# Issue one modulation-weight load ahead of a feed-forward weight load in a two-block transformer kernel

### Which function is being tuned?

```python
D_MODEL, SEQ, D_FF, N_MOD = 1024, 256, 2816, 6

def swiglu(x, w_gate, w_up, w_down):
    return (jax.nn.silu(x @ w_gate) * (x @ w_up)) @ w_down

# first block
h = h + 0.5 * swiglu(rms_norm(h, ln_ffn1), w1_gate, w1_up, w1_down)
...   # gated linear recurrence and latent attention
h = h + 0.5 * swiglu(rms_norm(h, ln_ffn2), w2_gate, w2_up, w2_down)
...
# second block
mod = jnp.einsum('bd,de->be', c, w_mod) + b_mod      # 1024 -> 6 * 1024
sh1, sc1, gt1, sh2, sc2, gt2 = jnp.split(mod, N_MOD, axis=-1)
...   # pooling, forgetting attention, 16 of 16384 experts for each head and token
```

### Which lines change?

At the end of the gate/up phase SyncE issued weight slot 22, weight slot 23 and then the last modulation load, number 11 of the layer. Now it issues slot 22, the modulation load and then slot 23. The other loads keep their order. It holds for both feed-forward layers.

```diff
@@ -394,9 +394,8 @@
                     turn(i)
                 ahead = slot + RAW + turns * 4
                 load(ahead)
-                load(ahead + 1)
                 load_mod(mod + 1 + 2 * turns)
-                for j in range(ahead + 2, slot + 2 * FB + DOWN_SLOTS + RAW):
+                for j in range(ahead + 1, slot + 2 * FB + DOWN_SLOTS + RAW):
                     load(j)
                     if mod == 0:
                         load_later(j - ahead - 4)
```

### Where does the old version spend its time?

How to read it: one execution, slowest core, us unless ns; L and a number is a source line. 1 busy time by engine, 2 the same in 40 slices (tenths; PEclk the granted TensorE clock), 3 DMA queues, 4 the chain that set the end, 5 groups by cost and what they waited for, 6 DMA issues and landing times.

```text
span 1552.8 us, 21098 instructions
## 1 busy us (share of the span) xinstructions
PE 1381.0 (89%) x7974; PEld 1053.6 (68%) x7974; DVE 1005.0 (65%) x1883; ACT 573.1 (37%) x1022; POOL 597.2 (38%) x399
## 2 busy tenths in 40 slices
PE   8999989999999999999999987777777777877876
PEld 8999989978999998899998952333333333333332
DVE  4887464545788644674553967777777777777655
ACT  4444345434444434655655422222222222222212
POOL 3434446412344444200205774444433444443540
PEclk9999999999999999999999999999999989998999
DMA  5777764313577654245324599999999999999994
GB/s 222 254 265 262 256 236 145 103 41 109 201 262 260 225 191 135 77 163 173 124 92 148 195 365 421 421 421 422 421 422 421 422 421 421 422 421 421 422 421 177
DMA packets 59782, 427.14 MB, mean 275 GB/s; under 512 B 6641, under 2 KB 6961, under 8 KB 8625
## 3 DMA queue, kind: packets, MB, share of 16 engines
q0 software_dynamic: 36864, 268.45, 41.7%
q1 hardware_dynamic: 22176, 156.38, 28.6%
q10 hardware_dynamic: 656, 1.18, 0.2%
HBM read 424.93 MB, written 1.05 MB: 274 GB/s over the span
## 4 chain that ended last, share of the span: by engine, by line
PE 46%; DMA 30%; DVE 8%; issue 8%; POOL 4%; ACT 3%; DVEq 0%; POOLq 0%; ACTq 0%; SPq 0%
DMA rows_x<-in_expert_uv,arena 27%; PE ps L456 8%; PE ps L451 8%; PE ps L452 8%; PE ps L930 4%; PE ps L933 4%; POOL wlo L333 4%; DMA ring<-in_w 3%; PE ps L528 1%; PE ps L529 1%; PE ps L530 1%; DVE arena L1803 1%; ACT whi L994 1%; DVE arena L1441 1%; PE ps L620 1%
## 5 line engine op out<-in xcount | busy, mean ns | idle before, releaser
L333 POOL TENSOR_TENSOR wlo<-ring,whi 128x1024 fp32r<-128x1024 f32 x118 | 294.0, 2496 | 474.0 <-ACT whi L994 473.9
L451 PE MATMUL ps<-nh,whi 128*128 128x256 f32 x1440 | 363.4, 289 | 8.2 <-ACT nh L1012 5.5
L994 ACT ACTIVATE whi<-ring 128x1024 fp32r<-128x1024 f32 x236 | 244.3, 1055 | 332.5 <-PE ps L456 151.4
L452 PE MATMUL ps<-nh,wlo 128*128 128x256 f32 x1440 | 355.1, 283 | 0.0
L451 PEld LDWEIGHTS ps<-nh,whi 128*128 128x128 f32 x1440 | 276.2, 192 | 13.6 <-issue 7.7
L452 PEld LDWEIGHTS ps<-nh,wlo 128*128 128x128 f32 x1440 | 276.6, 192 | 0.3
L333 DVE TENSOR_TENSOR wlo<-ring,whi 128x1024 fp32r<-128x1024 f32 x118 | 158.1, 1353 | 170.8 <-ACT whi L994 165.3
L456 PE MATMUL ps<-nl,whi 128*128 128x256 f32 x1440 | 209.2, 286 | 0.1
L456 PEld LDWEIGHTS ps<-nl,whi 128*128 128x128 f32 x1440 | 188.4, 192 | 4.7 <-DVE nl L1379 2.1
L1952 POOL DMA_INDIRECT arena<-in_expert_uv,arena x96 | 111.4, 1160 | 136.2 <-PE ps L933 121.6
L1803 DVE CUSTOM_DVE_ANT_0 arena<-arena 128x1024 f32<-128x1024 f32 x96 | 124.6, 1298 | 38.6 <-DMA arena<-in_expert_uv,arena 34.2
(11 more groups left out here) (316 smaller groups left out, 2361.9 us busy)
## 6 DMA issues: line engine op xcount, KB each, us to landing
ring<-in_w SPq DMA_DIRECT2D x118, 1024.0 KB, 4.9
arena<-in_wmod SPq DMA_DIRECT2D x24, 1024.0 KB, 4.9
small<-in_small SPq DMA_DIRECT2D x2, 938.5 KB, 8.4
arena<-in_expert_uv,arena POOLq DMA_INDIRECT x96, 26.5
h<-in_x SPq DMA_DIRECT2D x2, 512.0 KB, 5.4
keys<-in_keys SPq DMA_DIRECT2D x1, 1024.0 KB, 9.3
rows_w<-in_expert_uv,arena POOLq DMA_INDIRECT x64, 25.7
small<-in_small SPq DMA_DIRECT2D x1, 939.0 KB, 9.4
```

Of the source, the lines that this page charges most:

```text
L333: return v.tensor_tensor(wlo[:, tile % TILES, :], ring[:, tile // 2 % RAW, at:at + TILE], whi[:, tile % TILES, :].bitcast(F32), ALU.subtract)
L451: mm(to, hi[:, k, :], nh[:, k, :], start=(k == 0), stop=False)
L452: mm(to, lo[:, k, :], nh[:, k, :], start=False, stop=False)
L994: fn(whi[:, tile % TILES, :], ring[:, slot % RAW, at:at + TILE], ACT.Copy).then_inc(S("high_w"), 1)
```

### How fast was the old version?

| what | value |
|---|---|
| median of 3 runs | 1554.15 us (1552.44 to 1554.61) |
| profiled execution | 1554.61 us, span 1552.8 us, granted clock 0.968 |
| TensorE busy | 1381.0 us, 89% of the span |
| VectorE / ScalarE / GpSimd busy | 1005.0 / 573.1 / 597.2 us |
| load of a weight slot, 1 MB, x118 | median 4.9 us from issue to landing |
| load of a modulation slot, 1 MB, x24 | median 4.9 us from issue to landing |
| high part of one tile on ScalarE | mean 1055 ns |
| low part of one tile on VectorE / GpSimd | mean 1353 / 2496 ns |

### What happened to the run time?

Run time went up by 0.65%.

The changed kernel takes 1563.0 us (median of 9 runs, 1558.07 to 1567.63) against 1551.86 us (1551.07 to 1554.61) for the kernel before. The ratio is 1.0065 with a 95% interval of 1.005 to 1.0081: slower by 10 us (the two medians lie 11 us apart).

The account below looks back on a forecast made before the run. TensorE was taken to bound the kernel; stalls of 3.7 and 0.3 us plus 0.2 us for later loads, with no gain, made +4.2 us, 1558.3 us, set slightly lower at 1558.0 us, range 1555.2 to 1561.0.

Parts of the forecast that it names:

- TensorE bounds the phase and a stall passes to the end: End of both gate/up phases: TensorE is busy all of the time from 530 to 540 us, so any stall reaches the end.
- The load would be read 8.7 us after the modulation load was issued: Slot 23, taking the place behind the modulation load, is first read by ScalarE 8.7 us after that load's issue.
- The rival: Slot 23 streams with the modulation load, lands 5 us after issue; second-layer stall 0.4 us, 1554.6 us in all.
- A stall of 0.3 us in the first layer: First layer: TensorE wants slot 23 at 162.7 us, it is ready near 163.0, a stall of about 0.3 us.
- A stall of 3.7 us in the second layer: Second layer: TensorE wants slot 23 at 529.7 us, it is ready near 533.4, a stall of about 3.7 us.
- The 0.2 us forecast for later loads: Following loads of the odd ring half are late, with about 1 us to spare: another 0.2 us in all.

### Why the prediction had the direction right and the size wrong

The forecast was +4.2 us (1558.0 us, with a range of 1555.2 to 1561.0), all of it TensorE waiting for one late load. Measured were 1563.0 us and +10 us. The forecast time lies nearer to the measured one than its step deserves, since it was counted from 1554.15 us and the kernel before came out at 1551.86 us.

**The main cause.** The change put the second load of down weights (slot 23 of the layer's 1 MB weight slots; 0 to 21 hold gate and up, 22 is the first of down) behind a wait for a sum of VectorE and behind 1 MB of modulation weights. In the profiled execution it reached ScalarE at 162.62 us in the first layer, where the kernel before read it at 154.76 us, 7.9 us earlier. In the kernel before the slot's first low part was done at 157.1 us and TensorE wanted it near 161.4 us, so 4.3 us of the delay were slack, and TensorE ran dry for 3.4 us there and for 2.2 us in the second layer. Each time its granted clock fell to half for about 10 us, which cost another 5 us. Over all executions compared the kernel is slower by a ratio of 1.0065 (1.005 to 1.0081), 10 us. With the wait kept and the megabyte taken from in front of the load, the kernel was only 2.6 us slower than before and showed no halved clock around the slot. It was read at 158.96 us there: the wait alone took 4.2 of the 4.3 us of slack, and the megabyte added 3.7 us that had nothing left to hide in. A megabyte in front of the slot without the wait was not tried.

**TensorE bounds the phase and a stall passes to the end: right but for one wait.** The end of the first feed-forward layer came 5.0 us later in the profiled execution, that of the second 12.8 us, and the end of the kernel 13.5 us. The two layers are separate losses: with the change in the first alone the ratio was 1.0024, in the second alone 1.0048. Only a 4.2 us wait at the end of the first layer took up part of it, by shrinking to 1.0 us.

**The load would be read 8.7 us after the modulation load was issued: near in size, in part by luck.** It was 8.6 us in the first layer (154.04 to 162.62) and 7.4 us in the second. The 8.7 us were read from slot 24 in the second layer of the kernel before, which was taken to go out right behind the modulation load at 522.39 us. It went out 1.5 us later (SyncE's queue in the kernel before), since the half of the two-slot weight buffer that it goes to was not free yet:

```profile
523.86 0.33 SPq L353 DMA_DIRECT2D ring<-in_w  x1
```

From its own issue it took 7.2 us (523.86 to 531.08), while slot 23 goes out only 0.4 us behind the modulation load and took 8.1 us in the first layer and 7.0 in the second. The rival, that the two loads stream side by side and slot 23 lands as fast as alone, falls by comparison with the run in which nothing stood in front of it: there it was read 4.9 and 5.1 us after its issue.

**A stall of 0.3 us in the first layer: mis-sized, 3.4 us.** Two terms were wrong. First, the prediction took the time at which VectorE read the product of slot 21, the last of gate and up (156.99 us), for the time at which TensorE began slot 22. VectorE was late there; the matmul itself had begun 1.3 us earlier (timeline of TensorE in the kernel before):

```profile
155.66 0.35 PE L528 MATMUL ps<-gh,whi 128*128 128x256 f32 x1 [0.54 <-DVE wlo L333]
```

The gate/up phase of the kernel before thus ended near 155.6 us and not near 157. Second, the prediction took the issue time of the modulation load, 151.91 us, as fixed. It was 154.04 us in the kernel after, because VectorE's seven sums took 5.71 us and not 3.61: two of them stand out, while GpSimd worked on a low part (timelines of both in the kernel after):

```profile
150.85 3.10 DVE L1440 SCALAR_TENSOR_TENSOR arena<-arena,vec 128x256 f32<-128x256 f32 x2
...
151.28 2.40 POOL L333 TENSOR_TENSOR wlo<-ring,whi 128x1024 fp32r<-128x1024 f32 x1 [3.88 <-ACT whi L993]
```

The pair takes about 1 us when it is undisturbed; here it ended as GpSimd did, near 153.7 to 154.0 us. The Trainium skill, "SBUF — State Buffer", "SBUF: two separate sides", says that VectorE's instructions with two SBUF inputs and GpSimd's take turns on a shared pair of ports, each holding it for a whole instruction; the rows agree. The kernel before shows 5.71 us in its second layer too, so this was there to be read. The change is not the cause: in the first layer the sums took 5.6 to 5.8 us in seven of the ten profiled kernels, old and new orders among them, and 3.6 us in three, so the prediction had read the rarer case. A load that waits for such a sum takes over its scatter.

**A stall of 3.7 us in the second layer: over-sized, 2.2 us measured.** Slot 23 was read after 7.4 us and not 8.7, for the reason above. The 0.2 us forecast for later loads into the same half of the weight buffer didn't show in the profile: TensorE had no further wait for weights up to the end of either layer.

**Left out: the gate block behind the late slot.** ScalarE and VectorE convert slot 23 before they finish the last block of the gate (the product of gate and up, which TensorE multiplies with the down weights), and so TensorE, just released, waited again for 0.85 us. With the gate block put first on both engines this wait was gone and the ratio was 1.0035; how much of that gain came from the block itself is open. It may be more than the wait: with the change in one layer only, no such wait followed the stall and the clock was back after 3.4 us, while in the changed kernel one followed in each layer and it took 10.2 us. What makes the difference was not tested.

**Left out, and the step that failed most: the clock.** The sum priced idle time of TensorE at its own length and put nothing on what follows it. In the profiled execution 3.4 us of idle time were followed by 10 us at a granted clock of 0.50, with 25 products in a window of 5 us that holds 44 otherwise. The trace of the kernel before could have told: its 4.2 us wait at the end of the first layer was followed by 6.8 us at the halved clock. That idle time alone does this was shown with the old order of loads: TensorE held for 5.8 and 4.2 us ran at 0.50 afterwards and the kernel took 1568.75 us; with dummy products in most of the same time the clock stayed at 1.00 and it took 1563.37 us. In the changed kernel dummy products kept the clock at 1.00 as well, and the ratio was 1.0041 instead of 1.0065. So the waiting alone, forecast at 4.2 us, cost roughly 6.4 us and the clock roughly 4 us more in the median, as the intervals of the two ratios touch; in the profiled execution the clock cost 10 us. The Trainium skill, "TensorE: Matmul & The Clock Gate", "HAM oscillation — how this bites in real kernels", describes this for a loop with a wait at each of its tiles: a wait for DMA lets the clock drop and the next stretch of products starts cold, at a penalty of half the throttled time. The trace agrees: here that is half of 10 us, 5 us in each layer.

**The scatter.** Nine executions of the changed kernel spread over 9.6 us, nine of the kernel before over 3.5 us, and 23 of the kernel before in later runs over 6.7 us. In 26 executions of the changed kernel the long ones have the lower mean granted clock: 0.961 in the eight above 1566 us, 0.966 in the six below 1560 us; 23 executions of the kernel before had a mean of 0.966 too. An estimate from these: 0.005 of 1563 us is 8 us, as much as lies between the two groups (1567.1 and 1558.9 us). So the shortest executions seem to have had little of the halved clock, which none of them was profiled to show. With TensorE's idle time filled, five executions spread over 1.5 us; that filling narrows the spread is likely and not shown by so few. Why the clock stays low for longer in one execution than in another is open.

### What carries over to other kernels?

Before moving a load, look at what the load that takes its place waits for, and charge the moved one with that wait plus the bytes then in front of it (here the slot was read 7.9 us later, against a slack of 4.3 us; the wait alone would just have fitted). Take the time at which TensorE needs data from TensorE's own rows, not from the engine that reads its result. Price a stall of TensorE of some microseconds at more than its length: look in the trace of before for the granted clock after its existing stalls, and add half of the time that it stays low, as a range. Here that was 1.7 to 5 us for each stall.

### What did the runs show of the hardware that was not expected?

- Stalls of about 2 us were enough. In the feed-forward layers of the ten profiled kernels each stall of TensorE from 2.05 to 5.8 us came with a halved clock, and none of 1.7 us or less did. It fell about 1 us after the end of the 3.4 and 2.2 us stalls of the changed kernel, and in the 5.8 us one while TensorE was still idle.
- How long it stayed low did not follow the length of the stall: 10.2 us after 3.37 and 2.17 us, 3.4 us after 3.39 and 2.11 us, 6.8 us after 4.2 us (twice), 10.3 us after 5.8 us. It came back while TensorE worked on at half speed.
- 1 MB in front of a load on the same queue delayed its first use by 3.2 us in the first layer (4.9 to 8.1 us from issue) and by 1.9 us in the second (5.1 to 7.0 us).
- One VectorE sum of 0.5 us took 2.59 us while a GpSimd subtraction of 2.40 us ran.
